# Expert rounds of a MoE layer: five one-time weight slots in round 0, gathers and scatters in separate PSUM banks, outputs copied by bank

## The edit

Five further pieces of SBUF are used once each, for units 4, 5, 14, 15 and 16 of round 0, so 17 units can be loaded before TensorE frees one. Three of these pieces were the zeroed buffers or lie in them. Round 0 has no scatters, round 1 copies into `ysum` instead of adding. Gathers alternate between banks 6 and 7; scatters use banks 2 to 5, those of the down output, each after its copy. ScalarE copies the output bank by bank as each is finished, and takes the sigmoid after the last gate unit (unit 14 of the round) instead of after the last up unit. The eighth scatter moves behind the transposes. In the final flush, three of the four banks are multiplied as soon as each is done. The load of unit 12 waits for `nb_ready` where its slot's load waited for `xn2_ready`.

```diff
-        slots = [ring[:, i, :] for i in range(SLOTS)] + [acc_col[:], bias[:, 2 * D:3 * D], g1b[:], bias[:, 0:D]]
+        slots = [ring[:, i, :] for i in range(SLOTS)] + [acc_col[:], bias[:, 2 * D:3 * D], g1b[:], bias[:, 0:D],
+                                                       keyval[:, 2 * KC * P:2 * KC * P + D], y_pair, bias[:, D:2 * D],
+                                                       ysum[:, 0, :], ysum[:, 1, :]]
...
+        FIRST_ROUND = [0, 1, 2, 3, None, None, *range(4, MOE_SLOTS), None, None, None]
...
-            for j in range(MOE_SLOTS):
+            for j in range(MOE_SLOTS + EXTRA_SLOTS):
...
+                elif j == 4:
+                    sp.wait_ge(pe_freed, freed_after("wout", 0, 0))
...
-                elif j == SLOTS + 2:
-                    sp.wait_ge(xn2_ready, 4 * TB)
...
+                elif m == SLOTS + 2:
+                    sp.wait_ge(nb_ready, TB)
+                elif j == len(FIRST_ROUND) - 2:
+                    sp.wait_ge(route_mm, 1)
...
-            g.memset(y_pair, 0.0).then_inc(moe_zeroed, 1)
-            g.memset(scatter, 0.0).then_inc(moe_zeroed, 1)
-            pool.wait_ge(route_mm, 1)
-            g.memset(ysum, 0.0).then_inc(moe_zeroed, 1)
...
-                act.wait_ge(pe_freed, q * PAIR_UNITS + (PE_BASE + 16))
+                act.wait_ge(pe_freed, q * PAIR_UNITS + (PE_BASE + 14))
                 sc.activation(e_gate, ps[:, 0, :], ACT.Sigmoid).then_inc(e_ready, 1)
...
-                act.wait_ge(misc_full, q * MISC_PAIR + 12)
-                sc.copy(y_pair, psf[:, 2 * BN:6 * BN]).then_inc(ysb_ready, 1)
...
+                for n in range(4):
+                    if n < 3:
+                        act.wait_ge(y_done, q * 3 + (n + 1))
+                    else:
+                        act.wait_ge(pe_freed, q * PAIR_UNITS + (PE_BASE + 24))
+                    sc.copy(y_pair[:, n * BN:(n + 1) * BN], ps[:, 2 + n, :]).then_inc(y_copied, 1)
...
+                def add_to_tokens(i):
+
+                    c, n = i // 4, i % 4
+                    if c == 0:
+                        pe.wait_ge(y_copied, copied * 4 + (n - 3))
+                    else:
+                        pe.wait_ge(sum_taken, q * 8 + (n - 7))
+                    mm(ps[:, SUM_BANKS[i], :], scatter[:, c * P:(c + 1) * P], y_pair[:, n * BN:(n + 1) * BN],
+                       start=True, stop=True).then_inc(sum_full, 1)
...
-                for i in (6, 7):
-                    scatter_bank(use, i)
+                if not first:
+                    add_to_tokens(6)
                 pe.wait_ge(hid_ready, q + 1)
...
+                if not first:
+                    add_to_tokens(7)
                 pe.wait_ge(hidT_ready, q + 1)
...
                     for n in range(4):
+                        if k == 0 and not first:
+                            pe.wait_ge(sum_taken, q * 8 + (n - 3))
...
-            with pe.Fori(0, PAIRS) as p:
+            pair_pe(0, 0, 0, True)
+            with pe.Fori(1, PAIRS) as p:
                 pair_pe(p, 0, p)
...
-            with dve.Fori(0, PAIRS) as p:
+            pair_dve(0, 0, 0, first=True)
+            pair_dve(1, 1, 0, fresh=True)
+            with dve.Fori(2, PAIRS) as p:
                 pair_dve(p, p, 0)
```

More of the change, by code:

```diff
@@ L52 @@
 MOE_SLOTS = 12
+EXTRA_SLOTS = 5
 SMALL = 7
@@ L187 @@
 N_SMALL = 11
-MISC_PAIR = 12
+SUM_BANKS = (2, 3, 4, 5, 2, 3, 4, 5)
 MOE_STEPS, MOE_FLUSH_STEPS, MOE_START_STEPS = 1, 12, 3
@@ L328, in build @@
         more = sb("more", [P, PASSES], I32)
-        full = [sem(f"ring_full_{i}") for i in range(MOE_SLOTS)]
+        full = [sem(f"ring_full_{i}") for i in range(MOE_SLOTS + EXTRA_SLOTS)]
         pe_freed = sem("pe_freed")
@@ L373, in build @@
                              "rank_full", "route_ready"))
-        moe_zeroed = sem("moe_zeroed")
         rexp_in, rexp_out = sem("rexp_in"), sem("rexp_out")
[L376 to L379, removed]
+        x_full, x_taken, sum_full, sum_taken, sel_ready, e_ready, hid_ready, y_done = (
+            sem(n) for n in ("x_full", "x_taken", "sum_full", "sum_taken", "sel_ready", "e_ready", "hid_ready", "y_done"))
+        y_copied, selg_ready, moe_s, fin_s = (
+            sem(n) for n in ("y_copied", "selg_ready", "moe_steps", "fin_steps"))
         gated, flush_full = sem("gated"), sem("flush_full")
@@ L430, in ada_done, with round_slot, pair_slot, pair_value @@
             return need[UNITS.index(("ada", KC - 1, sixth))][1]
[L432 to L441, removed]
+        def round_slot(m):
+            m %= MOE_SLOTS
+            return SLOTS + m if m < 2 else (N_UNITS + m - 2) % SLOTS if m < SLOTS + 2 else m
+        FIRST_ROUND = [0, 1, 2, 3, None, None, *range(4, MOE_SLOTS), None, None, None]
+        def pair_slot(j, first):
+            if first and j < len(FIRST_ROUND):
+                once = FIRST_ROUND[:j].count(None)
+                return MOE_SLOTS + once if FIRST_ROUND[j] is None else round_slot(FIRST_ROUND[j])
+            return round_slot(j - EXTRA_SLOTS)
+        def pair_value(j, first):
+            s = pair_slot(j, first)
+            turns = 1 if first and j < len(FIRST_ROUND) else (j - EXTRA_SLOTS) // MOE_SLOTS + 1
+            return 16 * ((uses[s] if s < SLOTS else 0) + turns)
         PAIR_FULL = 16 * PAIR_UNITS // MOE_SLOTS
@@ L467, in _, with load @@
                     sp.dma_start(slot, w_out[a * P:(a + 1) * P, :]).then_inc(full[n % SLOTS], 16)
-            def load(j, p, q):
+            def load(j, p, q, freed=None):
                 what, which, quarter = pair_unit(j)
-                slot = slots[pair_slot(j)]
+                slot = slots[pair_slot(j, False)]
                 if what == "down":
@@ L481, in load @@
                     dst = slot.rearrange("p (k n) -> p k n", k=4)
-                value = sp.snap(q * PAIR_UNITS + (PE_BASE + j - MOE_SLOTS + 1))
-                sp.wait_ge(pe_freed, value)
-                sp.dma_start(dst, src).then_inc(full[pair_slot(j)], 16)
+                if freed is None:
+                    freed = sp.snap(q * PAIR_UNITS + (PE_BASE + j - MOE_SLOTS + 1))
+                sp.wait_ge(pe_freed, freed)
+                sp.dma_start(dst, src).then_inc(full[pair_slot(j, False)], 16)
             HALF = PAIR_UNITS // 2
-            for j in range(MOE_SLOTS):
+            for j in range(MOE_SLOTS + EXTRA_SLOTS):
                 what, which, quarter = pair_unit(j)
-                w = w_gate if what == "gate" else w_up
+                if what == "down":
+                    src = w_down[which * DE + quarter * P:which * DE + (quarter + 1) * P, :]
+                    dst = slots[pair_slot(j, True)]
+                else:
+                    w = w_gate if what == "gate" else w_up
+                    src = w[which * D + quarter * 4 * P:which * D + (quarter + 1) * 4 * P, :].rearrange("(p k) n -> p k n", k=4)
+                    dst = slots[pair_slot(j, True)].rearrange("p (k n) -> p k n", k=4)
+                m = FIRST_ROUND[j]
                 if j == 0:
@@ L494, in _ @@
                     sp.wait_ge(m_ready, 6)
-                elif 2 <= j < SLOTS + 2:
-                    who, count = need[N_UNITS + j - 2 - SLOTS]
+                elif j == 4:
+                    sp.wait_ge(pe_freed, freed_after("wout", 0, 0))
+                elif m is not None and 2 <= m < SLOTS + 2:
+                    who, count = need[N_UNITS + m - 2 - SLOTS]
                     sp.wait_ge(pe_freed if who == "pe" else dve_freed, count)
-                elif j == SLOTS + 2:
-                    sp.wait_ge(xn2_ready, 4 * TB)
[L500 to L503, removed]
+                elif m == SLOTS + 2:
+                    sp.wait_ge(nb_ready, TB)
+                elif j == len(FIRST_ROUND) - 2:
+                    sp.wait_ge(route_mm, 1)
+                sp.dma_start(dst, src).then_inc(full[pair_slot(j, True)], 16)
+            for n in range(MOE_SLOTS + EXTRA_SLOTS, PAIR_UNITS + HALF):
+                p, j = divmod(n, PAIR_UNITS)
+                m = n - EXTRA_SLOTS - MOE_SLOTS
+                load(j, p, p, PE_BASE + 1 + FIRST_ROUND.index(m) if m < MOE_SLOTS else None)
+            with sp.Fori(1, PAIRS - 1) as p:
                 for j in range(HALF, PAIR_UNITS):
@@ L831, in _, with pair_act @@
             sc.activation(g2b[:], psf[:, 4 * BN:8 * BN], ACT.Identity, bias=1.0).then_inc(g2_taken, 1)
-            def pair_act(q, last=False):
-                act.wait_ge(pe_freed, q * PAIR_UNITS + (PE_BASE + 16))
+            def pair_act(q, first=False, last=False):
+                act.wait_ge(pe_freed, q * PAIR_UNITS + (PE_BASE + 14))
                 sc.activation(e_gate, ps[:, 0, :], ACT.Sigmoid).then_inc(e_ready, 1)
@@ L839, in pair_act @@
                     return
-                act.wait_ge(pe_freed, q * PAIR_UNITS + (PE_BASE + 24))
-                act.wait_ge(misc_full, q * MISC_PAIR + 12)
-                sc.copy(y_pair, psf[:, 2 * BN:6 * BN]).then_inc(ysb_ready, 1)
-            with act.Fori(0, PAIRS - 1) as p:
+                if not first:
```

(83 more changed lines are left out.)

## The computation

```python
def hierarchical_moe(h, w_rg, b_rg, w_re, b_re, w_gate, w_up, w_down):
    ...
    # top-1 group of 4, then top-2 of the 8 experts in it
    gate = p_group[:, None] * top_p / jnp.sum(top_p, -1, keepdims=True)
    expert = g_sel[:, None] * EXPERTS_PER_GROUP + top_e
    ...
    def expert_block(args):
        xblk, e = args
        hid = jax.nn.silu(xblk @ w_gate[e]) * (xblk @ w_up[e])
        return hid @ w_down[e]
    ...
    y = yb[dest] * w_flat[order][:, None].astype(h.dtype)
    out = jax.ops.segment_sum(y, tok_sorted, num_segments=N)

# around it
h = layer_norm(x) * (1.0 + sc2) + sh2
y = hierarchical_moe(h, ...)
x = layer_norm(alpha * x + (1.0 + g2) * y, ln2_g[l], ln2_b[l])
```

## The kernel as it stood

| | before |
|---|---|
| median of three runs | 1585.67 us |
| profiled execution, its own time | 1590.18 us |
| span of the trace | 1588.3 us |
| TensorE matmuls busy | 1497.3 us, 94% |
| VectorE busy | 581.6 us, 37% |
| ScalarE busy | 154.0 us, 10% |
| read from HBM | 573.18 MB, 362 GB/s over the span |
| TensorE's share of the chain that ended last | 82% |
| of it gate and up (L1328) | 28% |
| of it down (L1350) | 14% |
| of it gathers (L1303) | 8% |
| of it scatters (L1278) | 5% |

### Its profile

One profiled execution on the slowest core, in us unless ns is written; L12 is line 12 of the kernel. 1 busy time (PEld: TensorE's weight loads), 2 busy tenths in 40 slices (PEclk: granted clock), 3 DMA queues, 4 the chain that ended last, 5 costly groups with the idle time before them and its releaser, 6 DMA issues.

```text
span 1588.3 us, 17853 instructions
## 1 busy us (share of the span) xinstructions
PE 1497.3 (94%) x6931; PEld 789.5 (50%) x6935; DVE 581.6 (37%) x883; ACT 154.0 (10%) x264; POOL 75.7 (5%) x87
## 2 busy tenths in 40 slices
PE   5799999999989989999999999999999999999994
PEld 2688887688654444434434434434434434434431
DVE  3765465666662173221222222222222222222227
ACT  1000211122320041000000000000000000000000
POOL 6900000000000010000000000000000000000000
PEclk9899999899989989999999999999999999999998
DMA  9979868569766644999999999999999999999992
GB/s 371 412 320 393 340 270 355 208 245 398 271 254 261 264 161 194 409 422 422 421 422 421 422 422 422 422 422 421 422 422 423 422 422 422 422 422 422 422 418 102
DMA packets 81303, 576.05 MB, mean 363 GB/s; under 512 B 10226, under 2 KB 10610, under 8 KB 11378
## 3 DMA queue, kind: packets, MB, share of 16 engines
q1 hardware_dynamic: 78480, 568.36, 87.2%
q10 hardware_dynamic: 2788, 7.21, 1.2%
HBM read 573.18 MB, written 2.10 MB: 362 GB/s over the span
## 4 chain that ended last, share of the span: by engine, by line
PE 82%; DVE 6%; ACT 2%; issue 1%; POOL 0%; DVEq 0%; POOLq 0%
PE ps L1328 28%; PE ps L1350 14%; PE ps L936 9%; PE ps L1303 8%; PE ps L1218 7%; PE ps L1278 5%; PE ps L962 4%; DVE keyval L1892 1%; PE ps L1082 1%; DVE work L1900 1%; DVE work L1902 1%; PE ps L1060 1%; PE ps L1337 1%; PE ps L1117 1%; ACT work L835 1%
## 5 line engine op out<-in xcount | busy, mean ns | idle before, releaser
L1328 PE MATMUL ps<-ring,keyval 128*64 128x512 f32 x1280 | 287.1, 595 | 0.0
L936 PE MATMUL ps<-featT,ring 128*128 128x256 f32 x928 | 221.8, 396 | 10.2 <-DVE featT L1445 9.6
L936 PEld LDWEIGHTS ps<-featT,ring 128*128 128x128 f32 x928 | 182.4, 200 | 37.7 <-DVE featT L1445 10.0
L1892 DVE TENSOR_SCALAR keyval<-ps,cols 128x128 f32<-128x128 f32 x256 | 87.5, 406 | 285.9 <-PE ps L1303 285.9
L1350 PE MATMUL ps<-ring,work 128*64 128x512 f32 x768 | 168.3, 594 | 7.3 <-ACT work L837 7.3
L1328 PEld LDWEIGHTS ps<-ring,keyval 128*64 128x64 f32 x1280 | 88.9, 137 | 168.5 <-issue 164.6
L1328 PE MATMUL ps<-bias,keyval 128*64 128x512 f32 x384 | 170.8, 594 | 0.0
L1874 DVE TENSOR_TENSOR featT<-featT,ps 128x512 f32<-128x512 f32 x128 | 86.4, 686 | 229.8 <-PE ps L1278 229.8
L1303 PEld LDWEIGHTS ps<-work,queryT 128*128 128x128 f32 x1024 | 121.5, 193 | 46.0 <-DVE featT L1874 28.9
L1278 PE MATMUL ps<-keyval,work 128*128 128x512 f32 x256 | 131.5, 626 | 5.3 <-DVE keyval L1892 2.8
L1303 PE MATMUL ps<-work,queryT 128*128 128x128 f32 x1024 | 130.9, 281 | 2.0 <-DVE work L1883 2.0
(11 more groups left out here) (292 smaller groups left out, 1268.5 us busy)
## 6 DMA issues: line engine op xcount, KB each, us to landing
ring<-in_w_up SPq DMA_DIRECT2D x96, 1024.0 KB, 12.3
ring<-in_w_down SPq DMA_DIRECT2D x96, 1024.0 KB, 9.4
ring<-in_w_ada SPq DMA_DIRECT2D x64, 1024.0 KB, 7.0
ring<-in_w_gate SPq DMA_DIRECT2D x64, 1024.0 KB, 12.1
ring<-in_w_in SPq DMA_DIRECT2D x40, 1024.0 KB, 8.9
ring<-in_w_mod SPq DMA_DIRECT2D x32, 1024.0 KB, 12.5
acc_col<-in_w_gate SPq DMA_DIRECT2D x32, 1024.0 KB, 9.8
bias<-in_w_gate SPq DMA_DIRECT2D x32, 1024.0 KB, 11.6
```

The lines of the kernel that those rows point to most:

```text
L936: return mm(ps[:, b, half * SEQ:(half + 1) * SEQ], lhsT, featT[:, k, :], start=first and half == 0, stop=final, skip_group_check=True)
L1328: last = mm(ps[e * WIN:(e + 1) * WIN, m, :], x_pair[:, k, e * WIN:(e + 1) * WIN], slots[pair_slot(j + e)][:, kk * BN:(kk + 1) * BN], start ...
L1892: ins = dve.tensor_scalar(x_pair[:, k, :], ps[:, 6 + 3 * b % 2, (k % 4) * P:(k % 4 + 1) * P], cols[:, 3, k:k + 1], cols[:, 2, k:k + 1], AL ...
```

## Timing with the edit

New time over old: 0.9917, so faster.

| | before | after |
|---|---|---|
| median, same chip, 10 runs each | 1586.3 us | 1574.54 us |
| range of the runs | 1579.82 to 1590.66 | 1566.48 to 1578.64 |
| ratio after / before, 95% interval | | 0.9917 (0.9898 to 0.9936) |
| profiled execution: its time, its span | 1590.18, 1588.3 us | 1572.73, 1570.9 us |
| first gather of round 0 starts | 607.95 us | 605.24 us |

A forecast was written before the change was run, and what follows sets the result against it. TensorE was taken as the limit, the weight stream almost in balance; 7.9 us (round 0), 13.5 us (waits) and 1.5 us (flush) made 23 us, just matched by the stream, giving 1563 us, range 1558 to 1573 us.

The forecast's parts named there:

- What bounds the kernel before: Expert rounds: TensorE limits at 59.50 us a round, the weight stream almost in balance at 59.6 us for 24 units.
- TensorE's savings: Expert rounds: bank, copy, sigmoid and scatter changes remove 0.9 of 1.05 us of waits a round, 13.5 us in 15 rounds.
- round 0 without its scatters: Round 0: two scatters take 1.98 us, so leaving out its eight saves TensorE 7.9 us.
- The stream ends 20 to 25 us earlier: Weight stream: early loads and earlier frees let it end 20 to 25 us sooner, as TensorE's 23 us requires.
- five units loaded ahead: Weight stream: five units fewer to move after the rounds begin, 5 x 2.48 = 12.4 us.
- earlier frees and less starving in round 0: Start of the rounds: first frees some 3 us sooner and less starving in round 0 give the stream about 10 us.
- The slack of 4 us: End of the weight stream: it ends near 1553 us, about 4 us before its last unit is used.
- The flush: Final flush: multiplies start inside the down projection, saving about 1.5 us.
- The sum: Whole kernel: 23 us saved for TensorE, matched by the stream's 20 to 25 us plus up to 4 us of slack.
- TensorE waits for weights in the last rounds: Last rounds: if the stream's gain falls short, TensorE waits for weights and a few us are lost.
- just enough: Weight stream: its gain of 20 to 25 us plus up to 4 us of slack just covers TensorE's savings.
- The ways in which the time would have ended on the other side: Early units slow the output projection, bank 2 to 5 waits delay down 1.5 us a round: 1592 us; slower chance 0.02.

## Review

### Why the prediction was right in direction and wrong in size

The main cause of the measured outcome: the change took more out of TensorE than was forecast, but the weight stream, 2.485 us for each 1 MiB unit, could not follow, and it now sets the end. With one twelfth of a round's bytes left out, the changed kernel took 1543.26 us instead of 1574.54; the kernel before, with the same cut, took 1587.78 us beside 1587.39.

- **What bounds the kernel before: right.** The forecast said that TensorE was the limit at 59.50 us a round with the stream almost in balance. Without a twelfth of the bytes its rounds stayed at 59.50 us. The stream's own round is 59.63 us, seen once it was the limit.
- **TensorE's savings: mechanism right, size too small.** The forecast was 0.9 us a round out of 1.05 us of idle time that the trace shows. It was 2.24 us (59.50 to 57.26). From the start of a round's first gather to its first gate matmul it fell from 6.35 to 5.48 us, from the last up matmul to down from 3.45 to 2.63 us, and two further gathers went from 1.97 to 1.78 us each. The shown idle time was too small a measure: gate matmuls whose recorded length is 594 ns follow each other at about 430 ns, so a part of each wait can lie inside the busy time. Start to start is what counts. For round 0 without its scatters 7.9 us was forecast; it fell from 60.8 to 53.5 us, 7.3 us, in two kernels with the same round 0 and the same fall of the clock in the first gathers as before, and to 51.9 us in the trace of the changed kernel, where the clock did not fall there.
- **The stream ends 20 to 25 us earlier: this is the step that failed.** The two parts of that term were 12.4 us for five units loaded ahead and "about 10 us" for earlier frees and less starving in round 0. Counted from the first gather, the last unit landed after 941.5 us before and after 936.0 us in the changed kernel: 5.5 us, of which 1.6 us are the clock. The five slots gave 4.4 us: with them taken away, the last unit landed after 942.0 us and the kernel took 1578.56 us. Most of the rest of their 12.4 us was given back in rounds 0 and 1, where the stream moved 374 instead of 407 GB/s from 612 to 700 us, as a slot used once frees nothing for the next unit. The earlier frees are worth about 4.5 us by an estimate, not 10: without the slots the first load behind a free was issued 9.05 us after the first gather instead of 11.44, which is 2.4 us, and the stream then moved 416 GB/s (614 to 700 us) instead of 405 (620 to 700 us), about 2 us. But without the slots the last unit landed no earlier than before, 942.0 against 941.5 us. What took these 4.5 us back was not in the forecast: ScalarE's loads for the last norm.
- **The slack of 4 us: wrong, it was 8 us.** The forecast took the 131 GB/s from 1552 to 1556 us for the end of the weight stream. Those bytes are the gain and bias of the last norm, loaded by ScalarE on another queue. The last weight unit was issued at 1537.33 us and landed 12.1 us later, at 1549.4 us, and TensorE first used it at 1557.65 us. From 1549.5 to 1554 us only ScalarE's queue (q10) moves anything:

```profile
1537.33 0.43 SPq L485 DMA_DIRECT2D bias<-in_w_down  x1
bias<-in_w_down SPq DMA_DIRECT2D x1, 1024.0 KB, 12.1
q10 hardware_dynamic: 222, 1.56, 84.1%
```

- **The norm's loads, a term that the forecast had at nothing.** ScalarE issues them behind its last copy of the hidden values. Before, that was at 1546.67 us, when all weights but the last 3 us of the stream had landed. In the changed kernel TensorE is ahead of the stream, so they are issued at 1522.73 us with the last weights still on their way, and from 1523 to 1541.3 us they move 2.10 MB (q10), which is 5.0 us at 422 GB/s. The last unit took 26.47 us from issue to landing, where the same unit took 21.17 us a round earlier:

```profile
1522.73 0.37 ACTq L876 DMA_DIRECT2D bias<-in_ln_g  x1
q10 hardware_dynamic: 288, 2.10, 27.4%
1455.44 21.17 DMA ring<-in_w_down
1514.73 26.47 DMA ring<-in_w_down
```

The kernel without the slots shows the same, 26.44 us against 21.15. No run moved these loads behind the weights, so their price is read from the traces and not shown by an experiment.

- **The flush: right.** From the end of the last down projection to the end of the span it is 25.9 us after 27.1, where 1.5 us was forecast as gain.
- **The sum.** The last unit lands 5.5 us earlier, the slack of 8.0 us is used up and the flush gives 1.2 us: 14.7 us from the traces, 13.1 without the 1.6 us of the clock, and 13.2 us by the ratio of the runs, against 23 us forecast. The forecast had named this case, that TensorE waits for weights in the last rounds, but called the stream's gain "just enough". With fewer bytes to load, the rounds ended 912.4 us after the first gather instead of 939.8, so the stream was 27 us short of what TensorE could now use, 29 us with the clock falling in both, and from the seventh round on every round had a wait for it.
- **The ways in which the time would have ended on the other side** did not come: with the slots and the old rounds the kernel was still faster than before (1582.13 against 1587.39 us), so the early loads cost nothing that shows, and no wait for banks 2 to 5 is in the chain. The 1592 us given for this case does not add up either: a delay of 1.5 us in 15 rounds is 22.5 us, which only cancels the 23 us saved, and no price was given for the loads beside the output projection.

The Trainium skill, page "DMA: Bandwidth & Descriptors", section "Bandwidth", lists 425 GB/s for a 16 MB load on one core; this trace agrees, with 422 GB/s for queued loads of 1 MiB. The same section of the Trainium skill puts each core at about 358 GB/s when both cores that share an HBM domain stream; the kernel runs on one core, and no run here shows that case. The Trainium skill's page "Perfetto Trace Analysis", section "Identifying the Most-Contended Engine", holds that matmul busy share is no good measure of how close a kernel is to the roofline, the most that the engine could do; the trace agrees, with TensorE 98% busy before (235.78 of 240 us) and yet 2.24 us a round to be saved.

### What to carry to other kernels

Where two resources are within a per cent of each other, a gain on one is worth no more than the other's head start: sum both to the end before adding up savings. Before a stretch of transfers is called the end of a stream, look at which queue moves them: here the last 4 us were another engine's loads. And an engine that gets ahead issues its later loads earlier, where they take time from a stream that has become the limit. A buffer that is used once moves its bytes forward but returns no place, so part of its head start is lost again as soon as the ring must carry the stream alone; look at the transfer rate in the first rounds after it. To tell which of two balanced resources is the limit, take a twelfth of the work from one and see whether the time moves.

### What the runs showed of the hardware

The stream's top pace is steady: 422 GB/s from 1000 to 1500 us in both kernels in which it was the limit, and 59.6 us a round. Two queues share that rate: from 1531 to 1537 us of the changed kernel the weights' queue moved 1.47 MB and ScalarE's 1.05 MB, together 421 GB/s. Before the change TensorE's round of 59.50 us drew practically the same rate, so a full DMA share (1.01) was no sign that the stream was the limit. TensorE, idle for 5.32 us in the last round, came back at half clock: 0.50 granted (1.2 of 2.4 GHz) from 1536 to 1538 us, and the next sixteen matmul records took 4.97 us instead of 3.65. The same fall came in every trace about the start of the rounds, from 597 to 600 us in the changed kernel and during the first gathers in the five others: before the change TensorE was busy for 1.35 of the 4 us from 604 to 608 us, and from 609 to 611 us the granted clock was 0.50.

```profile
1536.00:1538.00 2.00, 1.90 (x6) 0.75 (x8) 0.00 (x0) 0.00 (x0) 0.00 (x0) 0.50 1.02 426
```
